# A two-layer decoder kernel: startup chains rearranged, low halves cut in four, top-k rounds and a rescaling moved

### What is the reference?

```python
# first layer
h = concat([meta, x]);  xn = rms_norm(h, norm1_g);  p = xn @ w_in
u_pool, q, c_lat, q_idx, k_idx, w_idx, cb, cc, cu, g_raw = split(p)
y_a = pool_mixer(u_pool, pool_w, pool_scale) @ w_a     # windows 2, 4, 8, 16
score = sum_h relu(q_idx_h . k_idx) * w_idx_h          # 8 index heads
sel = top_k(score, 128)                                # per query; attention only there
y_b = attention(q, c_lat[sel]) @ w_b
y_c = (cb * causal_conv3(cc * cu, conv_w)) @ w_c
h = h + (g0 * y_a + g1 * y_b + g2 * y_c) @ w_o         # g = sigmoid(g_raw + b_gate)
h = h + swiglu(rms_norm(h, norm2_g))
x = rms_norm(h, final_g)[meta:]
# second layer
x = x + 0.5 * swiglu(rms_norm(x, ffn1_norm))           # then two attentions, swiglu, a gated embedding
```

### What was edited?

It has these parts. (1) ACT loads the activation table that holds the square root right at the start, and takes the first weights' high half ahead of block 0 and the second ahead of block 2. (2) The squares alternate between `sq` and `rt`, so that ACT runs up to two blocks ahead of DVE. (3) `low` does every chunk in four instructions, and `low_quarters` falls away. (4) `sc` is cleared by POOL at the start, and the first head of a query block is added by `scalar_tensor_tensor` as the others are. (5) `cv` gets a second buffer and both halves of a chunk are scaled out of PSUM before either is convolved. (6) Eight search steps before the gate loop are taken out (three behind the second conv chunk, five ahead of the second gated conv), and `some_search(2)` in the gate loop becomes `some_search(4)`. (7) The pooled matmuls move from ahead of chunk C_CB + 1 to between its halves. (8) The rescaling of `hT` moves from `closing_root` to behind the gate-up loop of that feed-forward, reading its factor from `ssum`.

```diff
-        cv = at("cv", 20784, [P, TM])
+        cv = [at("cv0", 20784, [P, TM])[:], at("cv1", 24384, [P, TM])[:]]
...
             def low(c, per=0, i=None):
-                n = n_cols(c)
+                n = n_cols(c) // 4
                 pool.wait_ge(w_hi, lin(c + 1, per, i))
-                pool.tensor_tensor(wlo[:, c % 2, 0:n], raw[:, c % 2, 0:n], whi[:, c % 2, 0:n].bitcast(F32),
-                                   ALU.subtract).then_inc(w_lo, 1)
+                for part in range(4):
+                    cs = slice(n * part, n * part + n)
+                    ins = pool.tensor_tensor(wlo[:, c % 2, cs], raw[:, c % 2, cs], whi[:, c % 2, cs].bitcast(F32), ALU.subtract)
+                ins.then_inc(w_lo, 1)
...
             pool.wait_ge(consts, 9)
+            pool.memset(sc[:], 0.0).then_inc(sc_zero, 1)
...
-            pe.wait_ge(misc_in, 32)
-            pe.wait_ge(acc_free, 2 * C_CB)
-            for g in range(4):
-                pe.wait_ge(pooled_done, g + 1)
-                pe.matmul(ps[:, 2 * g + 1, :], pwt[:, g, :], pooled[:, g, :], start=True, stop=True).then_inc(mix_done, 1)
-            chunk(C_CB + 1, xh, xl)
+            def mix_pools():
...
+            chunk(C_CB + 1, xh, xl, between=mix_pools)
...
             act.dma_start(vec[:, 0:V_ROWS], I["vec"]).then_inc(vec_in, 16)
+            act.preload_act_table_set("sqrt_and_others")
...
             for n in range(DK):
-                act.wait_ge(x_in[n], 16)
-                gained(n, V_N1, lo=0)
                 if n in (0, 2):
                     z = n // 2
                     act.wait_ge(lat_in[z], 16)
                     act.activation(whi[:, 0, half * z:half * z + half], raw[:, 0, half * z:half * z + half],
                                    ACT.Copy).then_inc((lat_hi, w_hi)[z], 1)
+                act.wait_ge(x_in[n], 16)
+                gained(n, V_N1, lo=0)
             high(1)
             for n in range(DK):
-                added(0, n)
-                square(n, lo=0)
+                if n >= 2:
+                    act.wait_ge(ssum_done, n)
+                act.activation((sq, rt)[n % 2][:], hT[:, n, :], ACT.Square).then_inc(sq_done, 1)
...
-                for n in range(DK):
-                    x = hT[:, n, META:TM]
-                    stt(x, x, vec[:, V_FIN + n:V_FIN + n + 1], r, ALU.mult, ALU.mult).then_inc(xn_done, 1)
-                dve.wait_ge(xn_done, DK)
                 dve.wait_ge(rt2_done, 1)
...
                 d = C_D[f]
+                if f == 1:
+                    for n in range(DK):
+                        x = hT[:, n, META:TM]
+                        stt(x, x, vec[:, V_FIN + n:V_FIN + n + 1], ssum[:, META:TM], ALU.mult, ALU.mult).then_inc(xn_done, 1)
+                    dve.wait_ge(xn_done, DK)
                 clear(S + 1)
...
             for n in range(DK):
-                add_square(0, n, lo=0)
+                dve.wait_ge(sq_done, n + 1)
+                dve.wait_ge(ssum_done, n + 1)
+                dve.tensor_tensor(ssum[:], ssum[:], (sq, rt)[n % 2][:], ALU.add).then_inc(ssum_done, 1)
...
-                if h == 0:
-                    dve.tensor_scalar(a, r, wi[:, q, h:h + 1], None, ALU.mult).then_inc(score_acc, 1)
-                else:
+                if n:
                     dve.wait_ge(score_acc, n)
-                    stt(a, r, wi[:, q, h:h + 1], a, ALU.mult, ALU.add).then_inc(score_acc, 1)
+                stt(a, r, wi[:, q, h:h + 1], a, ALU.mult, ALU.add).then_inc(score_acc, 1)
...
             for j in range(2):
                 for t in range(2):
+                    scaled_full(cv[t], C_CU + j, t)
+                for t in range(2):
                     g = 2 * j + t
-                    scaled_full(cv[:], C_CU + j, t)
...
-                some_search(5)
+                some_search(5 - 3 * j)
...
-            some_search(5)
             gated_conv(C_CB + 1)
...
-                        some_search(2)
+                        some_search(4)
...
-                    some_search(2)
+                    some_search(4)
```

More of the change, by code:

```diff
@@ L251, in build @@
             sem("ks_hi"), sem("ks_lo"), sem("qi_hi"), sem("qst_hi"), sem("qst_lo"), sem("wi_turned"), sem("wi_done"))
+        sc_zero = sem("sc_zero")
         s_ready, relu_done, score_acc = sem("s_ready"), sem("relu_done"), sem("score_acc")
@@ L482, in _ @@
             low(C_FV + 1)
[L484 to L490, removed]
             def stack_low(A, h, q, k, q1, k1, k2, chunks):
@@ L502, in _ @@
             stack_low(F, 0, qF, kF, qt1, kt1, kt2, C_SQ)
-            low_quarters(C_SQ)
+            low(C_SQ)
             stack_low(F, 1, qF, kF, qt1, kt1, kt2, C_SQ + 1)
@@ L523, in _ @@
                     if third == 2:
-                        low_quarters(C_SQ + j + 1)
+                        low(C_SQ + j + 1)
             B = att["sb"]
@@ L535, in _ @@
                     if third == 2 and j < 7:
-                        low_quarters(C_GF + j + 1)
+                        low(C_GF + j + 1)
             run(C_MX, C_D[2], 2)
@@ L698, in _ @@
             chunk(C_CB, xh, xl)
-            pe.wait_ge(misc_in, 32)
-            pe.wait_ge(acc_free, 2 * C_CB)
-            for g in range(4):
-                pe.wait_ge(pooled_done, g + 1)
-                pe.matmul(ps[:, 2 * g + 1, :], pwt[:, g, :], pooled[:, g, :], start=True, stop=True).then_inc(mix_done, 1)
-            chunk(C_CB + 1, xh, xl)
+            def mix_pools():
+                pe.wait_ge(misc_in, 32)
+                pe.wait_ge(acc_free, 2 * C_CB)
+                for g in range(4):
+                    pe.wait_ge(pooled_done, g + 1)
+                    pe.matmul(ps[:, 2 * g + 1, :], pwt[:, g, :], pooled[:, g, :], start=True, stop=True).then_inc(mix_done, 1)
+            chunk(C_CB + 1, xh, xl, between=mix_pools)
             with pe.Fori(0, 2) as i:
@@ L1584, in _ @@
             query(C_Q, 1)
+            dve.wait_ge(sc_zero, 1)
             def add_score(n):
@@ L1660, in _ @@
                 for t in range(2):
+                    scaled_full(cv[t], C_CU + j, t)
+                for t in range(2):
                     g = 2 * j + t
-                    scaled_full(cv[:], C_CU + j, t)
                     dve.wait_ge(acc_free, 2 * (C_CU + j) + t + 1)
-                    link(dve.tensor_tensor(cv[:], cv[:], cc[:, g, :], ALU.mult))
-                    link(dve.tensor_scalar(cy[:, g, :], cv[:, META - 2:TM - 2], vec[:, V_CW + g:V_CW + g + 1], None, ALU.mult))
+                    link(dve.tensor_tensor(cv[t], cv[t], cc[:, g, :], ALU.mult))
+                    link(dve.tensor_scalar(cy[:, g, :], cv[t][:, META - 2:TM - 2], vec[:, V_CW + g:V_CW + g + 1], None, ALU.mult))
                     for r in (1, 2):
                         w = V_CW + 4 * r + g
-                        link(stt(cy[:, g, :], cv[:, META - 2 + r:TM - 2 + r], vec[:, w:w + 1], cy[:, g, :], ALU.mult, ALU.add))
-                some_search(5)
+                        link(stt(cy[:, g, :], cv[t][:, META - 2 + r:TM - 2 + r], vec[:, w:w + 1], cy[:, g, :], ALU.mult, ALU.add))
+                some_search(5 - 3 * j)
             def gated_conv(c):
```

### Where does the old version spend its time?

One profiled execution on the slowest core, in us unless ns is written; L12 is line 12 of the kernel. 1 busy time (PEld: TensorE's weight loads), 2 busy tenths in 40 slices (PEclk: granted clock), 3 DMA queues, 4 the chain that ended last, 5 costly groups with the idle time before them and its releaser, 6 DMA issues.

```text
span 2153.0 us, 26077 instructions
## 1 busy us (share of the span) xinstructions
PE 2092.0 (97%) x9561; PEld 1678.2 (78%) x9561; DVE 1127.1 (52%) x1394; ACT 755.2 (35%) x1039; POOL 851.2 (40%) x276
## 2 busy tenths in 40 slices
PE   7998999999999999999999999998999999999999
PEld 6796887678888888878888887887667888888877
DVE  6789645544556651175664114565663556554114
ACT  5412323433322223332222224675653432222222
POOL 3233333033434444343344434454334444433432
PEclk9999999999999999999999999999999999999999
DMA  4131332113333322323332232211113233332232
GB/s 152 59 101 62 98 98 62 37 59 98 98 97 97 88 90 83 110 79 97 97 95 94 81 101 64 75 59 53 46 59 96 85 95 96 97 97 93 88 102 79
DMA packets 250056, 184.00 MB, mean 85 GB/s; under 512 B 7040, under 2 KB 247168, under 8 KB 249984
## 3 DMA queue, kind: packets, MB, share of 16 engines
q1 hardware_dynamic: 249296, 182.74, 28.2%
q10 hardware_dynamic: 688, 0.31, 0.1%
HBM read 180.93 MB, written 2.10 MB: 85 GB/s over the span
## 4 chain that ended last, share of the span: by engine, by line
PE 89%; DVE 5%; ACT 2%; POOL 2%; issue 2%; DMA 0%; SPq 0%; DVEq 0%; ACTq 0%; POOLq 0%
PE ps L547 27%; PE ps L548 27%; PE ps L549 27%; POOL wlo L489 1%; PE ps L765 1%; PE ps L750 1%; PE ps L908 1%; PE ps L831 1%; PE ps L832 1%; PE ps L833 1%; DVE sc L1432 1%; DVE pu L1931 0%; DVE ssum L1448 0%; DVE hT L1432 0%; DVE sc L1592 0%
## 5 line engine op out<-in xcount | busy, mean ns | idle before, releaser
L448 POOL TENSOR_TENSOR wlo<-raw,whi 128x2048 fp32r<-128x2048 f32 (+1 forms) x159 | 718.0, 4515 | 1127.6 <-ACT whi L1003 1124.8
L547 PE MATMUL ps<-xh,whi 128*128 128x512 f32 (+2 forms) x1912 | 742.8, 389 | 17.4 <-POOL wlo L459 9.3
L548 PE MATMUL ps<-xl,whi 128*128 128x512 f32 (+2 forms) x1912 | 734.2, 384 | 0.0
L549 PE MATMUL ps<-xh,wlo 128*128 128x512 f32 (+2 forms) x1912 | 730.7, 382 | 0.0
L1003 ACT ACTIVATE whi<-raw 128x2048 fp32r<-128x2048 f32 (+1 forms) x159 | 297.5, 1871 | 599.6 <-PE ps L549 598.3
L547 PEld LDWEIGHTS ps<-xh,whi 128*128 128x128 f32 (+1 forms) x1912 | 360.6, 189 | 97.1 <-issue 13.7
L549 PEld LDWEIGHTS ps<-xh,wlo 128*128 128x128 f32 (+1 forms) x1912 | 360.1, 188 | 73.7
L548 PEld LDWEIGHTS ps<-xl,whi 128*128 128x128 f32 (+1 forms) x1912 | 359.9, 188 | 71.4 <-issue 2.5
L1515 DVE TENSOR_TENSOR tmp<-tmp 128x512 f32<-128x512 f32 x66 | 306.1, 4638 | 113.2 <-ACT tmp L1045 113.0
L548 PE MATMUL ps<-fl,whi 128*128 128x512 f32 x528 | 209.3, 396 | 0.0
L549 PE MATMUL ps<-fh,wlo 128*128 128x512 f32 x528 | 209.3, 396 | 0.0
(11 more groups left out here) (295 smaller groups left out, 2254.8 us busy)
## 6 DMA issues: line engine op xcount, KB each, us to landing
raw<-in_w_in SPq DMA_DIRECT2D x90, 512.0 KB, 4.6
raw<-in_w_gate_up SPq DMA_DIRECT2D x44, 512.0 KB, 4.7
raw<-in_ffn_w_gate SPq DMA_DIRECT2D x44, 512.0 KB, 4.0
raw<-in_ffn_w_up SPq DMA_DIRECT2D x44, 512.0 KB, 5.2
raw<-in_ffn_w_down SPq DMA_DIRECT2D x32, 512.0 KB, 4.1
raw<-in_w_down SPq DMA_DIRECT2D x16, 512.0 KB, 3.9
raw<-in_ffn_w_down SPq DMA_DIRECT2D x16, 384.0 KB, 3.4
raw<-in_w_b SPq DMA_DIRECT2D x8, 512.0 KB, 4.0
```

Source lines behind the costliest of these rows:

```text
L448: pool.tensor_tensor(wlo[:, c % 2, 0:n], raw[:, c % 2, 0:n], whi[:, c % 2, 0:n].bitcast(F32), ALU.subtract).then_inc(w_lo, 1)
L547: pe.matmul(o, w_of(whi), xhi, start=first, stop=False)
L548: pe.matmul(o, w_of(whi), xlo, start=False, stop=False)
L549: return pe.matmul(o, w_of(wlo), xhi, start=False, stop=last)
```

### How long did it take before?

| what | value |
|---|---|
| runs | 2157.49, 2156.31, 2151.29 us; median 2156.31 |
| profiled execution, its own time | 2154.79 us |
| its span | 2153.0 us |
| granted TensorE clock, mean | 0.994 |
| DVE busy | 1127.1 us, 52% |
| ACT busy | 755.2 us, 35% |
| POOL busy | 851.2 us, 40% |
| DMA | 184.00 MB, 85 GB/s over the span |

### What happened to the run time?

Faster: a run takes 1.2% less time than it did.

The changed kernel takes 2128.97 us (median of four runs, 2128.38 to 2129.03). Four runs of the kernel before gave a median of 2153.80, and the ratio is 0.9883 with an interval of 0.9864 to 0.9901: faster by 1.2%. Its profiled execution took 2129.03 us, 25.76 less than the one of the kernel before (2154.79); the forecast said 2126 and 29.1 less.

The account below looks back on a forecast made before the run. The prediction took PE, busy 97% of the span, as the bound, leaving its waits and lost clock to win. Its terms summed to 29.1 us off 2154.8, so 2126 us, with a range of 2117 to 2138.

Parts of the forecast that it names:

- Start and first sums: Kernel start: PE begins the sums at 25.4 instead of 30.76, saving 5.3 us, plus 2.4 of clock.
- Scores: Score matmuls: quarters shorten PE's waits by 1.0 us and the clock holds, saving 3.3 more.
- Holds come back in pieces: Rival, sums and scores: DVE gets one turn a quarter, short waits add up, clock falls; 2135 us, chance 0.15.
- Conv and pools: Pooled matmuls behind the conv: the wait for a late-freed bank goes, 8.8 us, plus 1.5 of clock.
- Top-k rounds: Gate loop: 8 search rounds, 11.4 us of DVE work, move in, hidden by DVE's idle time; otherwise up to 11.
- Closing norm: First chunk behind the closing norm: moving the rescaling removes PE's wait, 3.6 us, plus 1.7 of clock.
- Selected attention: Attention over selected tokens: PE's waits for a DVE held by POOL go, 1.5 us, bounds 0 and 2.1.
- Low halves elsewhere: Other chunks: each low half up to 1.0 us longer, covered by POOL's idle time; no effect.
- The clock: PE's clock: fell behind single stalls of 2.4 us and more, not behind short ones; 8.95 us lost in all.
- POOL becomes the pace: Rival, 66 gate-up chunks: stretched low halves outgrow 4.5 us in hand; 2192 us at 1 us beyond, chance 0.03.
- the preload does not serve: Rival, start: the table is loaded again at the first copy, losing the 1.9 us lead; 2127 us, chance 0.08.
- rounds come back: Rival, gate loop: late DVE gives back up to 11 us of the 8.8 + 1.5; 2137 us, chance 0.08.

Follow-up runs that it names:

- whole low half, conv order undone: Changed kernel with the low half as one instruction again and the conv halves scaled one at a time before each is convolved: 2137.78 us.
- before, and quarters: Kernel before with nothing changed but the low half done in four quarters in all chunks: 2130.74 us.

### Why was the prediction right or wrong?

The time lay in the range, three microseconds above the forecast, and the sum was nearly right for reasons that were partly wrong. That is luck in part: the scores gave 3.2 less than forecast and the selected attention 1.5 more, and two terms held their number for another cause.

- **Start and first sums, 7.7, measured 6.82.** The turns of additions and quarters came as worked out (1.72 us a round; ends at 17.77, 19.49, 21.21, 22.92 for 17.5, 19.2, 20.9, 22.5). The other four come every 0.82, not 0.71. That the lead of 1.9 would not count, since the sums decide, was right: 0.1. POOL's low half, named as near, ended at 22.36 for 22.0, and PE waited 0.48 for it. What the step didn't say is which part carries the gain: quarters alone give 3.73, with the second squares buffer 6.46.
- **Scores, 1.0 + 3.3, measured 1.10.** This is the step that failed. The clock held, as forecast, and the waits in sum came near the forecast (4.4 for 4.15); but the step took a stop to cost what its row shows, and counted the stops wrongly. "PE waits 0.6, 0.8 and 0.8 us instead of 2.9 once" and three more such later had become ten waits, and a wait costs more than the waits view shows: scores 14 to 16 above start 1.44 and 1.43 us apart instead of the 0.82 of a step, so 0.61 is lost where the row has 0.34. Among the forty scores nine distances are 1.43 to 1.86; they are 6.0 us over nine steps of 0.82, where the view shows 3.8. These 2.2 us are most of what is missing. And two search rounds (73.50) stood between addition 15 and addition 16 (75.00), so that PE waited 0.8 at score 22; the prediction didn't look at what is queued between the scores. The rival *Holds come back in pieces* was right about the turns, one held score to a quarter, and wrong about the clock.
- The Trainium skill, "SBUF — State Buffer", section "Who interferes with whom", calls the port pair that DVE shares with GpSimd an exclusive lock, for which a DVE instruction with two SBUF inputs contends with a GpSimd instruction that reads SBUF. The trace agrees: the held scores, which have two such inputs, came one to a POOL piece at both sizes (1.44 and 0.90 us apart).
- **Conv and pools, 8.8 + 1.5, measured 10.45.** Right number, wrong reason. "5.6 + 5.65 is over 8.8, so the wait goes": neither of the two is needed. Undoing the move changed nothing, and the quarters alone take the wait away. Without quarters, move and scaling order do carry it, as worked out. The step put quarters down as "what quarters save on single held instructions", a remark without a number; it was the whole.
- **Top-k rounds.** Nothing lost in the gate loop, as forecast; and nothing gained.
- **Closing norm, 3.6 + 1.7, measured 5.45.** Again the number held and the cause was double: the move without quarters gives 5.45, the quarters alone 4.79.
- **Selected attention, 1.5 with an upper bound of 2.1, measured 2.97.** It comes from the quarters alone (0.0 without them). Four `tensor_scalar` of DVE that had been held 2.3 to 3.1 us are held 1.5 at most, and four stops went. The bound summed the waits as shown; the stops cost more, as in the scores.
- **Low halves elsewhere, 0, measured 0.** From the closing norm to the second layer's attentions the lead doesn't move.
- **The clock.** That "the clock fell behind single stalls of 2.4 us and more" doesn't hold as a bound. In front of the first sums waits of 2.59 us (whole low half, conv order undone) and 3.12 us (before, and quarters) left it at 1.00, while waits of 1.99 to 2.23 us brought it down in four runs. No wait under 1 us at the sums or the scores brought it down, as forecast.
- **POOL becomes the pace**, **the preload does not serve**, **rounds come back**: none of them happened.

So the forecast added nine terms where two edits did the work. Quarters alone 24.0, everything but quarters 15.8, both 25.7: for the most part the same waits, taken away twice.

### What carries over to other kernels?

When several edits of one change aim at the same waits, price first the one with the commonest cause, here a 4.6 us instruction that holds another engine, and then each other edit with that one done; a sum over the edits can come out right and still say nothing on which of them to keep. Count the stops of a pipelined engine, not only their length, and look at what stands queued between the short instructions of a chain that it follows. Where two engines take strict turns, the size of the piece is the pace: halving it in the one stage that followed it was worth 2 us more in that stage.

### What did the runs show of the hardware?

- A low half costs by the piece as well as by the column: 4.60 us for 2048 columns at once, 5.03 in four, and about 0.73 for the first piece of 256. The estimate of 1.12 from the Trainium skill, "GPSIMD Engine Reference", section 3.1, for a quarter is below the measured 1.29. (The records of POOL overlap a little: the four at 27.11 start 1.24 apart.)
- A piece with a turn of DVE beside it is itself longer: 1.29 alone, 1.47 with a held score, 1.75 with an addition of the squares.
- At the start the view gives a granted clock of 1.00, but 27 matmuls of 264 columns take the 5.96 us of the first window above, 0.22 apart; from 13.4 on they are 0.12 apart. The trace holds no clock record before 13.35, so the 1.00 there stands for no reading; by the pace it was the lower level. The faster pace doesn't come at a fixed time behind the start: with the first matmul at 7.3 to 7.6 it came between 10.3 and 13.4 (ten traces), with 9.3 to 9.5 between 13.1 and 15.2 (four traces, the one before included).
- The fall to 0.50 at 1453.80 follows a wait of 2.03 us for POOL. The same wait stands in all fourteen traces, the one before included, and the clock fell behind it in seven. With the waits at the first sums (2.00 and 2.13 brought a fall, 2.59 and 3.12 none), the length of a wait alone doesn't decide. What does stays open.
